# A hybrid decoder step: GpSimd sums squares over partitions for the norms of four tiles

## The chip, the cores and the metric

The kernel runs on one NeuronCore of a Trainium2 chip, in one launch. The metric is the device time of that launch in microseconds; the median of three runs of the kernel before is 1374.43 us (1374.01 to 1375.48).

## The reference, cut to what matters

One layer is applied to a prompt of 2048 tokens and to 8 decode sequences of 4 tokens. The model width is 1024. What is computed, shortened:

```python
h = _rmsnorm(x, norm_g)                       # over the 1024 features of a token
q, f, i, g_a, u, g_b, m_a, m_b = split(h @ w_in)
o, s_new = _hgrn2_chunked(q, k, v, logf, s0)  # 4 heads of 128, chunks of 32, a 128x128 state each
y_a = (_rmsnorm(o, hgrn_norm_g) * silu(g_a)) @ w_proj_a
y_b = (w_pool(pooled means of u) * pool_scale * silu(g_b)) @ w_proj_b
out = x + (sigmoid(m_a) * y_a + sigmoid(m_b) * y_b) @ w_out
y   = _rmsnorm(out, final_norm_g)             # again over 1024 features
```

`_rmsnorm` multiplies by the reciprocal root of the mean of squares. The first and the last of these norms are the ones that the change touches.

## The kernel before

**Tiles.** Tokens lie on the free axis, features on the 128 partitions. The 2080 tokens (2048 of the prompt, then the 32 decode tokens) are cut into five tiles of 416 columns. A tile has 8 blocks of 128 features, so a sum over 1024 features is a sum over 8 blocks and then over 128 partitions, for each of 416 columns.

**Units.** For each tile a loop over 56 units (`UNITS`) runs, the slots s = 0 to 55: 16 for the four heads (f, q, i, g), 8 for pooling (u, b), then gate blocks ma and mb and projections y (slots 24 to 47), then 8 output blocks. Each unit is 24 matmuls of 128x128 by 128x416 into an accumulator Z (four banks, used in turn): the fp32 product is made as three products of a high part and a low part, `three` at L516 to L521. In the y units TensorE makes two accumulators, ya and yb, of 12 matmuls each. Every engine has its own program, written out by hand in slots, and the engines meet through semaphores only; an engine that waits holds all that stands behind it in its program.

**Weights.** SP fetches the weight block of slot s + 2 when VectorE has made the low part of slot s (L415); ScalarE copies the high part, VectorE subtracts to make the low part, both three slots ahead (L793, L1035). TensorE waits for the low part (L712).

**The input's norm, for the next tile.** In slots 28 to 42 ScalarE squares the next tile's 8 blocks (L798) and GpSimd adds them in `xacc` (`x_sum`, L1538). At slot 44 VectorE folds the 128 partitions to 64 and splits the sum into a high and a low part stacked in one tile (`fold_squares`, L1423, four operations). At slot 46 (`XNORM`) TensorE multiplies this by a matrix of ones (L608), which gives every partition the whole sum, in PSUM bank B4; ScalarE makes exp(-0.5 ln(.)) of it (`x_norm`, L807), and from slot 47 VectorE applies it (`h_block`). For tile 0 the sum is made differently (`x_squares`, L775).

**The output's norm, of the tile before.** `y_sum` (L1544) adds the squares of 8 output blocks on GpSimd, the last of them in slot 0 of the next tile. VectorE folds at slot 2 (`y_split`), TensorE multiplies by ones at slot 4 (`y_squares`, L630, into B5), ScalarE makes the root at slot 4 behind the decays of head 0 (`y_norm`, L980), and VectorE applies it at slots 5, 6, 7 and 9 (`output`). The last tile's own output has another path at the end.

**GpSimd's other work.** It adds the two gated projections of each block (`merged`, L1592 to L1596, in the slot after each y unit), and makes the window sums of the pooling (`windows`, from slot 17). ScalarE waits for `merged` to make mhi, VectorE waits for mhi to make mlo.

**SP's queue.** Weights, inputs, outputs and a transposing round trip of keys and values through DRAM (`values_out`, `keys_out`, `values_in`, `keys_in`) go through SP in the order of its program. In slot 6 of the last tile it also fetches the decode states and the pooling history (L423 to L432), after a wait for `ysplit`, because the states take the place of the squares.

Of the kernel before, what the change touches and what calls it, by code (L numbers as in the profile page):

```python
# [19 lines left out]
F32 = mybir.dt.float32  # L20
# [5 lines left out]
P = 128  # L26
# [55 lines left out]
for _s in range(NU):  # L82
    for _h in range(H):
        if _s == 4 * _h + 12:
            B5_USES.append(("ssq", _h))
        if _s == 4 * _h + 7:
            B4_USES.append(("scores", _h))
        if _s == 4 * _h + 9:
            B5_USES.append(("o", _h))
    if _s == XNORM:  # L90
        B4_USES.append(("xssq", 0))
B5_USES.append(("yssq", 0))

# [18 lines left out]
RC_FIRST = G + 1  # L112
YNORM = 4
SPLIT_SOONER = [4 * _h + 5 for _h in range(H)]
# [3 lines left out]
def step_kernel(nc, xT, w_all, consts, w_pool, s_in, buf_in, yT, sp_out, pp_out, ss_out, ps_out):  # L118
    with ExitStack() as ctx:
# [154 lines left out]
        def sem(name):  # L274
# [12 lines left out]
        p_done, o_done, ssq_done, mix_done = sem("p_done"), sem("o_done"), sem("ssq_done"), sem("mix_done")  # L287
        xssq_done, yssq_done = sem("xssq_done"), sem("yssq_done")

# [16 lines left out]
        v_scaled, v_kept, vtm_landed = sem("v_scaled"), sem("v_kept"), sem("vtm_landed")  # L306
        ssplit, xsplit, ysplit = sem("ssplit"), sem("xsplit"), sem("ysplit")
        halves_added, xfolded, yfolded = sem("halves_added"), sem("xfolded"), sem("yfolded")
        ssplit_hi, xsplit_hi, ysplit_hi = sem("ssplit_hi"), sem("xsplit_hi"), sem("ysplit_hi")

        k_made, win_made, merged = sem("k_made"), sem("win_made"), sem("merged")
        xacc_made, yacc_made, masks = sem("xacc_made"), sem("yacc_made"), sem("masks")
        smasks, so_done, so_made, kh_made, split_k, split_v = (sem("smasks"), sem("so_done"), sem("so_made"), sem("kh_made"),
                                                               sem("split_k"),
# [73 lines left out]
        def _(sp):  # L388
# [13 lines left out]
            def tile(t, last):  # L402
                for s in range(NU):
# [19 lines left out]
                    if s == 6 and last:  # L423

                        sp.wait_ge(ysplit, t)
                        sp.dma_start(s0[0][:], s_in[0]).then_inc(s0_landed[0], 16)

                        sp.wait_ge(acc_done, t * NA)
                        sp.dma_start(s0[1][:], s_in[1]).then_inc(s0_landed[1], 16)

                        sp.wait_ge(h32_made, (TILES - 1) * KD)
                        sp.dma_start(exts[:, :, :, 0:BUF], buf_in).then_inc(buf_landed, 16)  # L432
# [82 lines left out]
        def _(pe):  # L515
# [7 lines left out]
            def small(t, last, s):  # L523
# [65 lines left out]
                if s in MIX_SLOT:  # L589
# [10 lines left out]
                    else:  # L600
                        pe.wait_ge(ybm_made, nth(t, G, g - 2))
                    three((B7, B6)[g % 2][:, 0:T], (wph[:, g, :], wplo[:, g, :]),
                          (pooled_hi[g % 2][:], pooled_lo[g % 2][:]), True, True).then_inc(mix_done, 1)
                if s == XNORM and not last:

                    pe.wait_ge(b4_read, b4_done(t, "xssq", 0) - 1)
                    pe.wait_ge(xsplit, t + 1)
                    pe.matmul(B4[:, 0:T], ones_r[:], sqh[:], start=True, stop=True).then_inc(xssq_done, 1)  # L608
                if s == YNORM and not first(t):
                    y_squares(t - 1, False)  # L610

# [17 lines left out]

            def y_squares(t, last):  # L630

                pe.wait_ge(ysplit, t + 1)
                pe.wait_ge(b5_read, b5_done(t, "yssq", 0) - 1)
                if not last:
                    pe.matmul(B5[:, 0:T], ones_r[:], sqh[:], start=True, stop=True).then_inc(yssq_done, 1)
                else:
                    pe.wait_ge(ybm_made, nth(t, G, G - 1))
                    for bank, c in zip((B5, B6), TAIL):
                        pe.matmul(bank[:, c], ones_r[:], sqh[:, c], start=True, stop=False)
                        pe.matmul(bank[:, c], ones_r[:], sql["y"][:, c], start=False, stop=False)  # L640
                    for i, (bank, c) in enumerate(zip((B5, B6), TAIL)):
                        pe.wait_ge(tail_squared, i + 1)
                        pe.matmul(bank[:, c], ones_r[:].bitcast(F32), ysq[(KD - 1) % 2][:, c], start=False,
                                  stop=True).then_inc(tail_summed, 1)

# [54 lines left out]
            def tile(t, last):  # L700
# [37 lines left out]
                if last:  # L738
                    y_squares(t, True)

# [51 lines left out]
        def _(act):  # L792
# [13 lines left out]

            def x_norm(value, out):  # L807

                act.wait_ge(xssq_done, value)
                act.activation(out[:], B4[:, 0:T], ACT.Ln, bias=eps_t[:], scale=1.0 / D).then_inc(b4_read, 1)  # L810

            def x_norm_exp(value, b4_value, out):
                act.wait_ge(b4_read, b4_value)
                act.activation(out[:], out[:], ACT.Exp, scale=-0.5).then_inc(xrs_made, 1)

# [42 lines left out]
            def tile(t, last):  # L858
                for s in range(NU):
# [94 lines left out]
                    if s == XNORM and not last:  # L954
                        act.preload_act_table_set(LN_EXP)
                        x_norm(t + 2, xrs)
                        x_norm_exp(t + 2, b4_done(t, "xssq", 0), xrs)
                    if kind == "y":
# [21 lines left out]
            def y_norm(t):  # L980

                act.wait_ge(yssq_done, t + 1)
                act.activation(yrs[:], B5[:, 0:T], ACT.Ln, bias=eps_t[:], scale=1.0 / D).then_inc(b5_read, 1)
                act.wait_ge(b5_read, b5_done(t, "yssq", 0))
                act.activation(yrs[:], yrs[:], ACT.Exp, scale=-0.5).then_inc(yrs_made, 1)
# [34 lines left out]
            for n in range(3, FIRST):  # L1020
                if n >= RING:
                    act.wait_ge(acc_done, n - RING + 1)
                split(0, n)
            x_norm(1, xrs0)
            x_norm_exp(1, 1, xrs0)
            act.wait_ge(lb_made, LB_STEPS)
# [7 lines left out]
        def _(dve):  # L1034
# [220 lines left out]
            def tile(t, last):  # L1255
                for s in range(NU):
# [14 lines left out]
                    if s == 50 and first(t):  # L1271
                        for v in vms:
                            dve.memset(v[:].bitcast(F32), 0.0)
                    if s == YNORM - 2 and not first(t):
                        y_split(t - 1, False)
                    if s in MIX_SLOT:
# [10 lines left out]
                    if s % 4 == 2 and 10 <= s <= 22:  # L1287
                        h = (s - 10) // 4
                        dve.wait_ge(osq_made, nth(t, H, h))

                        if h:
                            dve.wait_ge(ssq_done, nth(t, H, h - 1))
                        elif not first(t):
                            dve.wait_ge(yssq_done, t)
                        if first(t) or last:
                            split_squares(osq, "head", (ssplit_hi, ssplit), nth(t, H, h))
                        else:
                            dve.tensor_tensor(osq[LOWER], osq[LOWER], rst[LOWER], ALU.add).then_inc(halves_added, 1)
                            dve.wait_ge(halves_added, (t - 1) * H + h + 1)
                            stack_squares(osq, (ssplit_hi, ssplit), nth(t, H, h))  # L1300
                    if s == XNORM - 2 and not last:
                        dve.wait_ge(xacc_made, nth(t, KD - 1, KD - 2))
                        dve.wait_ge(ssq_done, nth(t, H, H - 1))
                        fold_squares(xacc, xsq[0], (xsplit_hi, xsplit), t + 1, xfolded)
                    for h in range(H):
# [91 lines left out]
                if last:  # L1397
                    y_split(t, True)
                    dve.wait_ge(acc_done, acc_ready(t, "out", KD - 1))
                    for c in TAIL:  # L1400
                        dve.tensor_tensor(xres[:, KD - 1, c], z_bank("out", KD - 1)[:, c], xres[:, KD - 1, c],
                                          ALU.add).then_inc(tail_made, 1)
                    output(t, range(KD))

            def y_split(t, last):

                dve.wait_ge(yacc_made, nth(t, KD - 1, KD - 3 if last else KD - 2))
                if last:
                    dve.wait_ge(ssq_done, nth(t, H, H - 1))
                else:  # L1410
                    dve.wait_ge(xssq_done, t + 2)
                if last:
                    split_squares(yacc, "y", (ysplit_hi, ysplit), t + 1)
                else:
                    fold_squares(yacc, ysq[0], (ysplit_hi, ysplit), t + 1, yfolded)

            def stack_squares(src, made, value):
# [3 lines left out]
                dve.tensor_tensor(sqh[UPPER], src[LOWER], sqh[LOWER].bitcast(F32), ALU.subtract).then_inc(made[1], 1)  # L1421

            def fold_squares(src, other, made, value, folded):  # L1423

                dve.tensor_copy(other[LOWER], src[UPPER]).then_inc(folded, 1)
                dve.wait_ge(folded, 2 * value - 1)
                dve.tensor_tensor(src[LOWER], src[LOWER], other[LOWER], ALU.add).then_inc(folded, 1)
                dve.wait_ge(folded, 2 * value)
                stack_squares(src, made, value)

# [98 lines left out]
        def _(pool):  # L1529
# [54 lines left out]
            def tile(t, last):  # L1584
                for s in range(NU):
                    if s == 0 and not first(t):
                        y_sum(t - 1, KD - 1)
                    for g in range(G):
                        if s == 17 + 2 * g:
                            windows(t, last, g)  # L1590
# [6 lines left out]
                    if s in XSQ_SLOT and not last and XSQ_SLOT[s]:  # L1597
                        x_sum(t, XSQ_SLOT[s])
                    if kind == "out" and j:
                        y_sum(t, j)  # L1600
# [105 lines left out]
```

## Time and profile before

| | us |
|---|---|
| median of three runs (lowest, highest) | 1374.43 (1374.01, 1375.48) |
| profiled execution: span, first to last instruction | 1372.1 |
| TensorE busy | 1359.5 (99%) |
| VectorE busy | 932.0 (68%) |
| ScalarE busy | 685.6 (50%) |
| GpSimd busy | 198.4 (14%) |

The profiled execution's span leaves out what lies around the first and the last instruction of the launch; the median of the runs has it. Times on the time lines count from the start of the span. A tile takes about 269 us, and where one tile is shown the others repeat it. Matmuls overlap each other, so the duration of one is longer than its distance to the next.

### The profile page before, as it was taken

Reading aid. Unit: us, or ns where it says so; the run is one execution under the profiler, and the core shown is the slowest. Engines: PE = TensorE matmul, PEld = TensorE weight load, DVE = VectorE, ACT = ScalarE, POOL = GpSimd, SP = SyncE. Lnnn points to the kernel's source line nnn. Section 1 sums busy time; section 2 is a strip of 40 time slices with the busy share of each in tenths; the row PEclk is TensorE's granted clock in tenths of the full one; section 3 lists DMA queues with packets and bytes.
Section 4 is the critical chain, followed back from the end, with each engine's and each line's share of the span. In section 5 each row is a group of like instructions: output and inputs, shape, how many; then the busy total and the mean of one; then the engine's idle time right before and its main releaser. Section 6 shows DMA issues by size and latency. Waiting matters only on the chain.

```text
span 1372.1 us, 21266 instructions
## 1 busy us (share of the span) xinstructions
PE 1359.5 (99%) x8272; PEld 1345.2 (98%) x8272; DVE 932.0 (68%) x1642; ACT 685.6 (50%) x992; POOL 198.4 (14%) x200
## 2 busy tenths in 40 slices
PE   9999999999999999999999999999999999999997
PEld 7999999999999999999999999999999999999997
DVE  7899655668975456788844567987445689964443
ACT  6565444355664344556643445665433556653332
POOL 2003021110031211001212110012220200130001
PEclk9999999999999999999999999999999999999999
DMA  6544533246535333465363335653532476534338
GB/s 207 140 131 127 208 122 122 94 130 200 143 108 212 118 123 107 129 193 147 98 222 110 121 110 144 171 156 126 189 122 96 136 170 205 178 108 173 118 100 94
DMA packets 140259, 195.91 MB, mean 143 GB/s; under 512 B 83712, under 2 KB 100480, under 8 KB 138496
## 3 DMA queue, kind: packets, MB, share of 16 engines
q1 hardware_dynamic: 140160, 194.56, 47.1%
q8 instruction: 66, 1.08, 0.3%
q14 instruction: 33, 0.27, 0.1%
HBM read 174.91 MB, written 19.61 MB: 142 GB/s over the span
## 4 chain that ended last, share of the span: by engine, by line
PE 92%; DVE 5%; DMA 1%; issue 1%; ACT 1%; SPq 0%; DVEq 0%; ACTq 0%
PE Z L519 29%; PE Z L521 28%; PE Z L520 28%; DVE wlo L1038 1%; DMA wraw<-w_all 1%; PE B L575 1%; PE B L668 1%; PE B L658 1%; PE B L552 0%; DVE xres L1441 0%; DVE snew L1198 0%; DVE h_b L1078 0%; PE B L519 0%; PE B L521 0%; PE B L520 0%
## 5 line engine op out<-in xcount | busy, mean ns | idle before, releaser
L1038 DVE TENSOR_TENSOR wlo<-wraw,whi 128x1024 fp32r<-128x1024 f32 x280 | 367.0, 1311 | 299.7 <-ACT whi L796 299.5
L519 PE MATMUL Z<-hhi,whi 128*128 128x416 f32 x1576 | 552.7, 351 | 0.0
L520 PE MATMUL Z<-hlo,whi 128*128 128x416 f32 x1576 | 549.4, 349 | 0.0
L521 PE MATMUL Z<-hhi,wlo 128*128 128x416 f32 x1576 | 549.4, 349 | 0.0
L796 ACT ACTIVATE whi<-wraw 128x1024 fp32r<-128x1024 f32 x280 | 295.9, 1057 | 425.2 <-PE Z L521 353.0
L519 PEld LDWEIGHTS Z<-hhi,whi 128*128 128x128 f32 x1576 | 296.0, 188 | 0.9 <-issue 0.6
L520 PEld LDWEIGHTS Z<-hlo,whi 128*128 128x128 f32 x1576 | 296.0, 188 | 0.5
L521 PEld LDWEIGHTS Z<-hhi,wlo 128*128 128x128 f32 x1576 | 295.9, 188 | 0.3
L521 PE MATMUL Z<-mhi,wlo 128*128 128x416 f32 x320 | 112.3, 351 | 0.0
L520 PE MATMUL Z<-mlo,whi 128*128 128x416 f32 x320 | 111.9, 350 | 0.0
L519 PE MATMUL Z<-mhi,whi 128*128 128x416 f32 x320 | 111.5, 348 | 0.0
L520 PE MATMUL Z<-ylo,whi 128*128 128x416 f32 x320 | 111.5, 348 | 0.0
L519 PE MATMUL Z<-yhi,whi 128*128 128x416 f32 x320 | 111.5, 348 | 0.0
L521 PE MATMUL Z<-yhi,wlo 128*128 128x416 f32 x320 | 111.5, 348 | 0.0
L1574 POOL TENSOR_TENSOR pa<-ext 128x430 f32<-128x430 f32 (+1 forms) x20 | 27.2, 1360 | 526.2 <-ACT ext L918 304.4
L1596 POOL TENSOR_TENSOR mA<-mA,mB 128x416 f32<-128x416 f32 x40 | 43.5, 1088 | 344.0 <-DVE mB L1241 344.0
L1241 DVE TENSOR_TENSOR mB<-Z,gB 128x416 f32<-128x416 f32 x40 | 23.7, 592 | 58.6 <-PE Z L521 58.3
L520 PEld LDWEIGHTS Z<-mlo,whi 128*128 128x128 f32 x320 | 60.1, 188 | 0.6
L519 PEld LDWEIGHTS Z<-mhi,whi 128*128 128x128 f32 x320 | 60.1, 188 | 0.1
L521 PEld LDWEIGHTS Z<-mhi,wlo 128*128 128x128 f32 x320 | 60.1, 188 | 0.0
L520 PEld LDWEIGHTS Z<-ylo,whi 128*128 128x128 f32 x320 | 60.1, 188 | 0.0
L521 PEld LDWEIGHTS Z<-yhi,wlo 128*128 128x128 f32 x320 | 60.1, 188 | 0.0
(252 smaller groups left out, 1555.2 us busy)
## 6 DMA issues: line engine op xcount, KB each, us to landing
wraw<-w_all SPq DMA_DIRECT2D x280, 512.0 KB, 3.5
xres<-xT SPq DMA_DIRECT2D x5, 1664.0 KB, 7.5
xin<-xT SPq DMA_DIRECT2D x4, 1664.0 KB, 7.8
yT<-xres SPq DMA_DIRECT2D x4, 1664.0 KB, 8.9
v_blocks<-h_vt SPq DMA_DIRECT2D x80, 52.0 KB, 3.1
vtm<-v_blocks SPq DMA_DIRECT2D x20, 192.0 KB, 3.9
ktm<-k_blocks SPq DMA_DIRECT2D x20, 192.0 KB, 3.6
k_blocks<-kt SPq DMA_DIRECT2D x64, 52.0 KB, 1.9
```

What stands on the lines that cost most here:

```text
L519: pe.matmul(out, wh, xh, start=first, stop=False)
L520: pe.matmul(out, wh, xl, start=False, stop=False)
L521: return pe.matmul(out, wl, xh, start=False, stop=final)
L575: mm = pe.matmul(B6[:, g * P:(g + 1) * P], ktm[:, g, :], vtm[:, g, :], start=True, stop=True)
L658: pe.matmul(B5[:, c], vtm[:, g, :], at_sb[:, c], start=(g == 0), stop=False, skip_group_check=True)
L668: pe.matmul(B5[:, g * P:(g + 1) * P], s_all[:, g, :], q4[h % 2][:, g].rearrange("p j n -> p (j n)"), start=False, stop=False, skip_group_c ...
L796: act.activation(whi[n % RING][:], raw(t, n)[:], ACT.Copy).then_inc(whi_made, 1)
L1038: dve.tensor_tensor(wlo[n % RING][:], raw(t, n)[:], whi[n % RING][:].bitcast(F32), ALU.subtract).then_inc(wlo_made, 1)
L1241: dve.tensor_tensor(out[j % 2][:], z_bank(acc, j)[:, 0:T], gate[j % 3][:], ALU.mult).then_inc(z_sem(acc, j), 1)
L1574: pool.tensor_tensor(wins(level)(first, BUF + n), a, b, ALU.add).then_inc(win_made, 1)
L1596: pool.tensor_tensor(mA[j % 2][:], mA[j % 2][:], mB[j % 2][:], ALU.add).then_inc(merged, 1)
```

## The change

In tiles 0 to 3 the folding on VectorE and the product with ones on TensorE go, for both norms. GpSimd sums over partitions instead, with one `partition_all_reduce` each: for the next tile's input right behind the last `x_sum` (slot 42), for the output right behind the last `y_sum` (slot 0 of the next tile). ScalarE's Ln and Exp read that result from SBUF. The first tile's input norm and the last tile's output norm stay as they were. With the old semaphores gone, SP's wait ahead of the decode states is now for `yln_made`, the Ln of the output norm of the tile before, and VectorE's waits for `ssq_done` are counted anew. Cut to what acts:

```diff
@@ sync
-                        sp.wait_ge(ysplit, t)
+                        sp.wait_ge(yln_made, t)
                         sp.dma_start(s0[0][:], s_in[0]).then_inc(s0_landed[0], 16)
@@ tensor
-                if s == XNORM and not last:
-                    pe.wait_ge(b4_read, b4_done(t, "xssq", 0) - 1)
-                    pe.wait_ge(xsplit, t + 1)
-                    pe.matmul(B4[:, 0:T], ones_r[:], sqh[:], start=True, stop=True).then_inc(xssq_done, 1)
-                if s == YNORM and not first(t):
-                    y_squares(t - 1, False)
@@ scalar, x_norm
+                act.wait_ge(xall_made, value)
+                act.activation(xrs[:], xrs[:], ACT.Ln, bias=eps_t[:], scale=1.0 / D).then_inc(xln_made, 1)
+                act.wait_ge(xln_made, value)
+                act.activation(xrs[:], xrs[:], ACT.Exp, scale=-0.5).then_inc(xrs_made, 1)
@@ scalar, y_norm
-                act.wait_ge(yssq_done, t + 1)
-                act.activation(yrs[:], B5[:, 0:T], ACT.Ln, bias=eps_t[:], scale=1.0 / D).then_inc(b5_read, 1)
+                act.wait_ge(yall_made, t + 1)
+                act.activation(yrs[:], yrs[:], ACT.Ln, bias=eps_t[:], scale=1.0 / D).then_inc(yln_made, 1)
@@ vector, tile
-                    if s == YNORM - 2 and not first(t):
-                        y_split(t - 1, False)
-                        if h:
-                            dve.wait_ge(ssq_done, nth(t, H, h - 1))
-                        elif not first(t):
-                            dve.wait_ge(yssq_done, t)
+                        if h or t:
+                            dve.wait_ge(ssq_done, t * H + h)
-                    if s == XNORM - 2 and not last:
-                        dve.wait_ge(xacc_made, nth(t, KD - 1, KD - 2))
-                        dve.wait_ge(ssq_done, nth(t, H, H - 1))
-                        fold_squares(xacc, xsq[0], (xsplit_hi, xsplit), t + 1, xfolded)
@@ gpsimd, tile
                     if s == 0 and not first(t):
                         y_sum(t - 1, KD - 1)
+                        pool.wait_ge(yacc_made, nth(t - 1, KD - 1, KD - 2))
+                        pool.partition_all_reduce(yrs[:], yacc[:], P, bass.bass_isa.ReduceOp.add).then_inc(yall_made, 1)
                     if s in XSQ_SLOT and not last and XSQ_SLOT[s]:
                         x_sum(t, XSQ_SLOT[s])
+                        if XSQ_SLOT[s] == KD - 1:
+                            pool.wait_ge(xacc_made, nth(t, KD - 1, KD - 2))
+                            pool.partition_all_reduce(xrs[:], xacc[:], P, bass.bass_isa.ReduceOp.add).then_inc(xall_made, 1)
```

## Rows read from the trace of the kernel before

**Rows 1.** The page: span, and each engine's busy time, share and instructions.

```profile
span 1372.1 us, 21266 instructions
PE 1359.5 (99%) x8272; PEld 1345.2 (98%) x8272; DVE 932.0 (68%) x1642; ACT 685.6 (50%) x992; POOL 198.4 (14%) x200
```

**Rows 2.** Waits of TensorE's matmuls, longest first: total, times, longest; two of four.

```profile
PE B L784 <- DVE ones_r L1450: 2.7, 1, 2.7
PE B L615 <- DVE vms L1351: 0.6, 1, 0.6
...
```

**Rows 3.** Groups by line, TensorE: busy us, mean ns, idle before; the removed products.

```profile
L635 PE MATMUL B<-sqh,ones_r 128*128 128x416 f32 x4 | 1.4, 356 | 0.0
L608 PE MATMUL B<-sqh,ones_r 128*128 128x416 f32 x4 | 1.4, 352 | 0.0
```

**Rows 4.** Time line of TensorE around L608 in tile 1: start, duration, instruction.

```profile
503.76 0.35 PE L608 MATMUL B<-sqh,ones_r 128*128 128x416 f32 x1
503.95 0.35 PE L519 MATMUL Z<-yhi,whi 128*128 128x416 f32 x1
```

**Rows 5.** Groups by line, VectorE: the longest of the four folding operations.

```profile
L1421 DVE TENSOR_TENSOR sqh<-xacc,sqh 64x416 fp32r<-64x416 f32 x4 | 2.3, 586 | 0.1
```

**Rows 6.** Time line of GpSimd in tile 1: last input sum, then merge 5.

```profile
488.03 1.28 POOL L1542 TENSOR_TENSOR xacc<-xacc,xsq 128x416 f32<-128x416 f32 x1 [4.71 <-ACT xsq L804]
495.67 1.09 POOL L1596 TENSOR_TENSOR mA<-mA,mB 128x416 f32<-128x416 f32 x1 [6.37 <-DVE mB L1241]
```

**Rows 7.** Page, DMA issues (KB, us to landing); then the landing line of L490.

```profile
wraw<-w_all SPq DMA_DIRECT2D x280, 512.0 KB, 3.5
...
DMA to landing us min/median/max: 2.5/3.6/4.1
```

**Rows 8.** Time line of ScalarE in tile 1, from mhi of block 5.

```profile
496.80 0.56 ACT L960 ACTIVATE mhi<-mA 128x416 fp32r<-128x416 f32 x1 [0.73 <-POOL mA L1596]
499.48 1.06 ACT L796 ACTIVATE whi<-wraw 128x1024 fp32r<-128x1024 f32 x1 [2.13 <-PE Z L521]
500.45 0.50 ACT L825 ACTIVATE gA<-Z 128x416 f32<-128x416 f32 x1
```

**Rows 9.** Time line of TensorE in tile 1: first matmul of y block 7.

```profile
508.43 0.35 PE L519 MATMUL Z<-yhi,whi 128*128 128x416 f32 x1
```

**Rows 10.** Time line of GpSimd: last output sum of tile 1, next window.

```profile
554.35 1.08 POOL L1548 TENSOR_TENSOR yacc<-yacc,ysq 128x416 f32<-128x416 f32 x1 [2.25 <-ACT ysq L991]
642.23 0.95 POOL L1574 TENSOR_TENSOR pa<-ext 128x430 f32<-128x430 f32 x1 [86.79 <-ACT ext L918]
```

**Rows 11.** Time lines of ScalarE and VectorE in tile 2: output Ln, first pooling mean.

```profile
573.66 0.59 ACT L983 ACTIVATE yrs<-B,eps_t 128x416 f32<-128x416 f32 x1
...
647.35 0.16 DVE L1222 TENSOR_TENSOR ptmp<-pa,rc 128x15 f32<-128x15 f32 x1
```

**Rows 12.** Time line of SP's queue, last tile: issue start, issue time.

```profile
1103.19 0.43 SPq L426 DMA_DIRECT2D s<-s_in  x1
...
1104.92 6.77 SPq L469 DMA_DIRECT2D v_blocks<-h_vt  x4
1111.73 1.97 SPq L416 DMA_DIRECT2D wraw<-w_all  x1
1114.36 1.92 SPq L481 DMA_DIRECT2D k_blocks<-kt  x4
...
1118.30 0.37 SPq L490 DMA_DIRECT2D ktm<-k_blocks  x1
```

**Rows 13.** Time lines of ScalarE and TensorE, last tile: Ln, value split, products.

```profile
1111.65 0.59 ACT L983 ACTIVATE yrs<-B,eps_t 128x416 f32<-128x416 f32 x1
1123.13 0.29 ACT L845 ACTIVATE vs<-vtm 32x128 fp32r<-32x128 f32 x1
...
1124.34 0.83 PE L575 MATMUL B<-vtm,ktm 128*128 128x128 f32 x6
1125.05 0.50 PE L615 MATMUL B<-vms,ks 96*128 96x512 f32 x1
```

More of the change, by code:

```diff
@@ L89 @@
             B5_USES.append(("o", _h))
-    if _s == XNORM:
-        B4_USES.append(("xssq", 0))
-B5_USES.append(("yssq", 0))
 C_NG, C_GN, C_PS, C_FG, C_LB = 0, 8, 9, 13, 21
@@ L112 @@
 RC_FIRST = G + 1
-YNORM = 4
 SPLIT_SOONER = [4 * _h + 5 for _h in range(H)]
@@ L287, in step_kernel @@
         p_done, o_done, ssq_done, mix_done = sem("p_done"), sem("o_done"), sem("ssq_done"), sem("mix_done")
-        xssq_done, yssq_done = sem("xssq_done"), sem("yssq_done")
+        xssq_done = sem("xssq_done")
         whi_made, sq_made, sg_made, sb_made = sem("whi_made"), sem("sq_made"), sem("sg_made"), sem("sb_made")
@@ L306, in step_kernel @@
         v_scaled, v_kept, vtm_landed = sem("v_scaled"), sem("v_kept"), sem("vtm_landed")
-        ssplit, xsplit, ysplit = sem("ssplit"), sem("xsplit"), sem("ysplit")
-        halves_added, xfolded, yfolded = sem("halves_added"), sem("xfolded"), sem("yfolded")
-        ssplit_hi, xsplit_hi, ysplit_hi = sem("ssplit_hi"), sem("xsplit_hi"), sem("ysplit_hi")
+        ssplit, ysplit = sem("ssplit"), sem("ysplit")
+        halves_added = sem("halves_added")
+        ssplit_hi, ysplit_hi = sem("ssplit_hi"), sem("ysplit_hi")
         k_made, win_made, merged = sem("k_made"), sem("win_made"), sem("merged")
         xacc_made, yacc_made, masks = sem("xacc_made"), sem("yacc_made"), sem("masks")
+        xall_made, yall_made, xln_made, yln_made = sem("xall_made"), sem("yall_made"), sem("xln_made"), sem("yln_made")
         smasks, so_done, so_made, kh_made, split_k, split_v = (sem("smasks"), sem("so_done"), sem("so_made"), sem("kh_made"),
@@ L628, in sample_states, with y_squares @@
                 mm.then_inc(so_done, 1)
[L630 to L644, printed above, removed]
+            def y_squares(t):
+                pe.wait_ge(ysplit, 1)
+                pe.wait_ge(b5_read, b5_done(t, "ssq", H - 1))
+                pe.wait_ge(ybm_made, nth(t, G, G - 1))
+                for bank, c in zip((B5, B6), TAIL):
+                    pe.matmul(bank[:, c], ones_r[:], sqh[:, c], start=True, stop=False)
+                    pe.matmul(bank[:, c], ones_r[:], sql["y"][:, c], start=False, stop=False)
+                for i, (bank, c) in enumerate(zip((B5, B6), TAIL)):
+                    pe.wait_ge(tail_squared, i + 1)
+                    pe.matmul(bank[:, c], ones_r[:].bitcast(F32), ysq[(KD - 1) % 2][:, c], start=False,
+                              stop=True).then_inc(tail_summed, 1)
             def sum_squares(bank, what, final=True):
@@ L738, in tile @@
                 if last:
-                    y_squares(t, True)
+                    y_squares(t)
             def first_unit():
@@ L805, in x_square, with first_norm, x_norm @@
                                ACT.Square).then_inc(xsq_made, 1)
[L807 to L814, printed above, removed]
+            def first_norm():
+                act.wait_ge(xssq_done, 1)
+                act.activation(xrs0[:], B4[:, 0:T], ACT.Ln, bias=eps_t[:], scale=1.0 / D).then_inc(b4_read, 1)
+                act.wait_ge(b4_read, 1)
+                act.activation(xrs0[:], xrs0[:], ACT.Exp, scale=-0.5).then_inc(xrs_made, 1)
+            def x_norm(value):
+                act.wait_ge(xall_made, value)
+                act.activation(xrs[:], xrs[:], ACT.Ln, bias=eps_t[:], scale=1.0 / D).then_inc(xln_made, 1)
+                act.wait_ge(xln_made, value)
+                act.activation(xrs[:], xrs[:], ACT.Exp, scale=-0.5).then_inc(xrs_made, 1)
             def h_hi(value, k):
@@ L955, in tile @@
                         act.preload_act_table_set(LN_EXP)
-                        x_norm(t + 2, xrs)
-                        x_norm_exp(t + 2, b4_done(t, "xssq", 0), xrs)
+                        x_norm(t + 1)
                     if kind == "y":
@@ L980, in y_norm @@
             def y_norm(t):
-                act.wait_ge(yssq_done, t + 1)
-                act.activation(yrs[:], B5[:, 0:T], ACT.Ln, bias=eps_t[:], scale=1.0 / D).then_inc(b5_read, 1)
-                act.wait_ge(b5_read, b5_done(t, "yssq", 0))
+                act.wait_ge(yall_made, t + 1)
+                act.activation(yrs[:], yrs[:], ACT.Ln, bias=eps_t[:], scale=1.0 / D).then_inc(yln_made, 1)
+                act.wait_ge(yln_made, t + 1)
                 act.activation(yrs[:], yrs[:], ACT.Exp, scale=-0.5).then_inc(yrs_made, 1)
@@ L1023, in _ @@
                 split(0, n)
-            x_norm(1, xrs0)
-            x_norm_exp(1, 1, xrs0)
+            first_norm()
             act.wait_ge(lb_made, LB_STEPS)
@@ L1397, in tile @@
                 if last:
-                    y_split(t, True)
+                    y_split(t)
                     dve.wait_ge(acc_done, acc_ready(t, "out", KD - 1))
@@ L1403, in tile, with y_split @@
                     output(t, range(KD))
[L1405 to L1415, printed above, removed]
+            def y_split(t):
+                dve.wait_ge(yacc_made, nth(t, KD - 1, KD - 3))
+                dve.wait_ge(ssq_done, nth(t, H, H - 1))
+                split_squares(yacc, "y", (ysplit_hi, ysplit), 1)
             def stack_squares(src, made, value):
@@ L1421, in stack_squares @@
                 dve.tensor_tensor(sqh[UPPER], src[LOWER], sqh[LOWER].bitcast(F32), ALU.subtract).then_inc(made[1], 1)
[L1423 to L1429, printed above, removed]
             def split_squares(src, what, made, value):
```

## The prediction

> **What bounds the kernel now.** I read the busy shares first: TensorE is busy 99% of the span [rows 1]. That alone could hide waiting, so the waits of TensorE came next: its longest is 2.7 us, before the first matmul of the launch, and the three others last 0.6 us or less [rows 2]. So TensorE hardly ever waits; the time is the sum of what it is given. Work taken from VectorE, ScalarE or GpSimd is worth nothing by itself, work taken from TensorE is worth what it occupies there, and any wait that reaches TensorE is paid in full. Then I read the removed products [rows 3, 4], and last the time lines around the places where the new instructions and the new wait stand.
>
> **What goes.** Eight products with ones leave TensorE, four at L608 and four at L635 [rows 3]. The listed 352 to 356 ns is a pipelined duration; the price is the distance to the next matmul: the product starts at 503.76 us and the next at 503.95 us [rows 4], 0.19 us. Eight times 0.19 is 1.5 us, 0.11% of the median. No more than this can be gained, because TensorE did not wait for the sums before either. VectorE loses four short operations at each of the eight places, the longest 0.59 us [rows 5]; that lies beside TensorE's work and counts as nothing. ScalarE keeps its Ln and Exp, from another source: nothing. The semaphores that TensorE and VectorE no longer wait on were early already: nothing.
>
> **What comes on GpSimd, for the input.** No row shows an all-reduce over partitions, so I bound it. Below: one pass over 128x416 takes GpSimd 1.09 us [rows 6]. Above: seven halvings of 128 partitions and seven steps to spread the result, each such a pass, 15.3 us. I take the middle, seven passes, 7.6 us, as a chain over partitions can overlap its steps. Alternating between two kinds of instruction may cost a pause before each; the trace has none, so its ends are 0 and the 3.5 us in which 512 KB reach the core [rows 7]; I take 1.3 us, about one more pass. One all-reduce with a pause on either side then holds GpSimd 10.2 us, between 1.1 and 22.3 us.
>
> Its cover: the last partial sum ends at 488.03 + 1.28 = 489.31 us, and GpSimd's next instruction, the merge of block 5, starts at 495.67 us [rows 6]. So with 10.2 us this merge comes 3.8 us late. Queued behind it: ScalarE waits for it to make mhi, and behind that in ScalarE's order stand the weight copy at 499.48 and the sigmoid at 500.45 us [rows 8]; VectorE waits too, for mhi, with the low part of that weight block behind it. The first of these that TensorE needs is the sigmoid: it frees the accumulator (they go round in four) that y block 7 opens at 508.43 us [rows 9]. Back from there by 0.50, 1.06, 0.56 and 1.09 us [rows 6, 8], the merge may start as late as 505.2 us. The cover is 505.2 - 489.3 = 15.9 us, and 10.2 us fits: nothing on TensorE. Each microsecond beyond costs four, one per tile.
>
> GPSIMD Engine Reference of the Trainium skill, section 2.1, says that the first call to freshly loaded GpSimd code pays a load of about 6 us (5.95 measured), which the profile doesn't show as an instruction. No run here shows it; if both switches paid it, an estimate by that page is 7.6 + 11.9 = 19.5 us, 3.6 us over the cover and 14 us more on the time, a case of rival 2 below.
>
> **For the output.** The last partial sum ends at 554.35 + 1.08 = 555.43 us [rows 10] and ScalarE's Ln, which now waits for the all-reduce, starts at 573.66 us [rows 11]: 18.2 us of cover for 7.6 + 1.3 us. GpSimd's next work is the first window at 642.23 us, read by VectorE at 647.35 us [rows 10, 11]; a pause of up to 4 us there is covered. Nothing.
>
> **The wait that is moved.** In the last tile SP waited for ysplit before it fetched the decode states; now it waits for yln_made, the end of ScalarE's Ln. Before, the first state load is issued at 1103.19 us [rows 12]. The Ln runs 1111.65 to 1112.24 us [rows 13], placed there by ScalarE's order behind the decays, so GpSimd can't make it earlier. SP stands still for 9.1 us, and everything behind is held: two state loads, the pooling history, the writing of v_blocks, a weight block, k_blocks, and the reads back of vtm and ktm [rows 12]. The end of that chain: ktm issued at 1118.30 us, with 2.5 to 4.1 us to landing, median 3.6 [rows 7, 12], so there at 1121.9; TensorE uses it at 1124.34 us [rows 13]. About 2.4 us are spare.
>
> How much of the 9.1 us arrives? At the least, with the queue empty: v_blocks issues in the 1.9 us that k_blocks takes instead of 6.77 us, and the weight block at once; then k_blocks starts at about 1116.5 us, ktm 3.9 us later (1114.36 to 1118.30) at 1120.4, landing at 1124.0: TensorE waits 0 to 1 us, the latter if vtm and the split of its values (1123.13 to 1125.05 us) [rows 13] come last. At the most, with the queue as full as before: v_blocks ends at 1120.8, the weight block at 1122.8, ktm starts at 1126.7 and lands at 1130.3: 6 us. The long issue of v_blocks stood right behind the two states and the history; the same three stand right ahead again, so I take the upper end, less one microsecond because the weight block issued just ahead of them will by then have landed: 5 us, once. It is not absorbed later, since TensorE has nothing to catch up with.
>
> **Sum.** The profiled execution has a span of 1372.1 us [rows 1], the median of the three runs is 1374.43 us; 2.3 us lie around the span and stay. 1374.4 - 1.5 + 5.0 = 1377.9 us, 1376 to 1380 us by the stall. What a measurement can tell from no change is about 0.2%, here 1371.7 to 1377.2 us.
>
> **Rivals.**
> 1. No new wait reaches TensorE, so it is not slower. Place: the vtm and ktm products of the last tile; it decides if the held SP chain is less than 2.4 us later there. For: the queue is emptier at 1112 than at 1103 us. Against: the history load, whose issue lies right ahead of the long one, comes again. 1374.4 - 1.5 = 1372.9 us, up to 1375.5.
> 2. GpSimd is late for the merge in all four tiles: it decides at 15.9 us. For: two pauses and an operation of unknown length in a place with only 6.4 us of true idleness. Against: the middle estimate fits. With the upper ends, 22.3 us, it is 6.4 us x 4 = 26 us, 1404 us; the case spans 1380 to 1410 us.
> 3. The all-reduce works through its columns one after another and takes tens of microseconds. Each 10 us past the cover would be 40 us on the input's side, and past some 27 us (18.2 and about 9 us of weights ahead) 40 us on the output's: 1450 us and more. Against: GpSimd's adds here take 1.09 us for 416 columns [rows 6], 2.6 ns each. GPSIMD Engine Reference of the Trainium skill, section 3.2, has 247,699 ns for a partition-axis reduce of 2048 columns; scaled to 416 that is an estimate of 50 us, and some 1600 us here. It is another operation, and no run here shows it.
>
> **How the numbers follow.** Forecast 0.36 (of it 0.08 with a stall of under 4.3 us, inside the 0.2%), rival 1 0.22, rival 2 0.32, rival 3 0.07, and 0.03 for a gain beyond the 1.5 us that I can't account for. Faster 0.03; same 0.22 + 0.08 = 0.30; slower 0.28 + 0.32 + 0.07 = 0.67. The range, 1372.5 to 1410 us, takes in rival 1 and rival 2 and leaves out rival 3 and the unexplained gain. The forecast's own range is 1376 to 1380 us.
>
> **What would show it.** Right: no waits of TensorE in tiles 0 to 3, one of about 5 us at L575's products or L615's in the last tile, state loads issued after yrs's Ln, the all-reduce under 10 us. Wrong: TensorE waiting on Z near the y blocks of every tile (rival 2 or 3), a merge that starts more than 10 us late, or no wait at all in the last tile (rival 1).

## The result and the profile after

The changed kernel takes 1385.77 us (median of 4 runs, 1385.23 to 1386.56) beside 1374.37 us: a ratio of 1.0084, 95% interval 1.0072 to 1.0096. It is 11.4 us slower; the profiled execution's span grew by the same, from 1372.1 to 1383.5 us. The waits of TensorE's matmuls (in all, times, longest) answer to [rows 2]:

```profile
PE B L572 <- ACT so L869: 6.3, 1, 6.3
PE Z L516 <- ACT gA L817: 3.8, 4, 1.4
PE B L771 <- DVE ones_r L1418: 2.7, 1, 2.7
PE B L605 <- DVE vms L1333: 0.7, 2, 0.4
PE B L630 <- ACT ysq L962: 0.4, 1, 0.4
```

Two are new. One stands once, ahead of the products of vtm and ktm (L572, before L575), 6.3 us. The other stands four times, where y block 7 opens an accumulator that ScalarE's sigmoid (`gA`) frees. GpSimd's time line in tile 1 answers to [rows 6]:

```profile
488.85 1.28 POOL L1510 TENSOR_TENSOR xacc<-xacc,xsq 128x416 f32<-128x416 f32 x1 [4.71 <-ACT xsq L791]
496.34 2.71 POOL L1571 PARTITION_ALL_REDUCE xsq<-xacc  x1 [6.21 <-issue]
506.89 1.07 POOL L1566 TENSOR_TENSOR mA<-mA,mB 128x416 f32<-128x416 f32 x1 [7.84 <-issue]
```

The all-reduce itself takes 2.71 us. Ahead of it GpSimd is idle for 6.21 us, and for 7.84 us ahead of the merge, though the data of both were there: the profile puts both down to issue. What stands in these gaps is in the rows of the two lines on GpSimd's own queue (durations, first and last start):

```profile
L1571 POOLq MODIFY_POOL_CONFIG  x8: 9/9/9, 219.9 to 1029.7; - x8
L1566 POOLq MODIFY_POOL_CONFIG  x8: 98/98/98, 228.8 to 1038.2; - x8
```

Eight each, two for each of the four changes of kind. In tile 0 the first is at 219.9 us, where the last sum ends, and the first ahead of the merge at 228.8 us, where the all-reduce ends. By their name these rows are orders to change the engine's configuration; the next instruction starts 6 to 8 us later. The all-reduce for the output (L1557) has the same idle time ahead of it, 23.4 us in four, but nothing waits for it: the Ln behind it still starts where the decays leave ScalarE, and the first window after it is not late. GpSimd's time line in tile 2 shows both, and the row below it the orders ahead of the windows on GpSimd's queue:

```profile
563.04 2.71 POOL L1557 PARTITION_ALL_REDUCE yrs<-yacc  x1 [5.91 <-issue]
643.72 0.94 POOL L1542 TENSOR_TENSOR pa<-ext 128x430 f32<-128x430 f32 x1 [77.97 <-ACT ext L910]
```

```profile
L1542 POOLq MODIFY_POOL_CONFIG  x8: 98/98/98, 297.2 to 1104.8; - x8
```

The first of these orders, at 297.2 us, stands where the output's all-reduce of tile 0 ends (294.51 + 2.71 us), some 77 us ahead of the window. The window's idle time ends with ScalarE's copy and with no pause behind it. So the change ahead of it was done while GpSimd had nothing else to do: it does not wait for the next instruction's data.

SP's queue in the last tile answers to [rows 12]:

```profile
1115.47 0.33 SPq L423 DMA_DIRECT2D s<-s_in  x1
...
1117.11 7.01 SPq L466 DMA_DIRECT2D v_blocks<-h_vt  x4
1124.16 0.49 SPq L413 DMA_DIRECT2D wraw<-w_all  x1
1124.76 2.03 SPq L478 DMA_DIRECT2D k_blocks<-kt  x4
...
1129.72 0.37 SPq L487 DMA_DIRECT2D ktm<-k_blocks  x1
```

From the first state load to ktm it takes 14.3 us, 15.1 before: 0.9 us of the 9.1 us are caught up. TensorE stands still from its last matmul at 1127.12 us, as its time line shows:

```profile
1127.12 0.35 PE L518 MATMUL Z<-hhi,wlo 128*128 128x416 f32 x1
1133.81 1.62 PE L572 MATMUL B<-vtm,ktm 128*128 128x128 f32 x6 [6.34 <-ACT so L869]
1135.76 0.79 PE L605 MATMUL B<-vms,ks 96*128 96x512 f32 x1 [0.33 <-DVE vms L1333]
1136.36 0.55 PE L516 MATMUL Z<-hhi,whi 128*128 128x416 f32 x1
1136.70 0.55 PE L517 MATMUL Z<-hlo,whi 128*128 128x416 f32 x1
```

The matmuls behind the wait are slower too: 0.34 us from one to the next in place of 0.19, the group at L572 takes 1.62 us and not 0.83 us as in [rows 13]. The windows around it (length, busy time and count of TensorE, weight loads, VectorE, ScalarE and GpSimd, granted clock, DMA) show why:

```profile
1127.00:1134.00 7.00, 0.66 (x4) 0.34 (x3) 4.31 (x8) 3.64 (x8) 0.00 (x0) 0.81 0.92 268
1134.00:1138.10 4.10, 3.77 (x13) 3.29 (x14) 4.00 (x11) 3.11 (x5) 0.00 (x0) 0.50 0.39 143
1138.10:1142.00 3.90, 3.90 (x24) 3.90 (x23) 3.79 (x8) 0.76 (x2) 0.00 (x0) 1.00 0.68 168
```

After the idle stretch the granted clock is at half, 1.2 of 2.4 GHz, until 1138.1 us.

**Theory.** Two separate costs: the late decode states (the wait at L572 and the clock behind it), and the pauses on both sides of the input's all-reduce, which make merge 5 late in four tiles. The eight removed products are the only gain. **Rivals.** The wait at L572 comes from GpSimd's late sum for the output; or each all-reduce brings its own pause; or a third cost, not seen in the waits, is there.

### The profile page after: what moved, and what is told of

It is laid out like the page before. It is cut to its first block, busy times and chain, and to the rows that moved or that the text cites. A ratio compares the mean times of both kernels' runs of the same rounds, so it can differ in the third digit from the quotient of the medians.

```text
span 1383.5 us, 21242 instructions
## 1 busy us (share of the span) xinstructions
PE 1360.9 (98%) x8264; PEld 1344.8 (97%) x8264; DVE 914.2 (66%) x1610; ACT 683.6 (49%) x992; POOL 219.6 (16%) x208
## 4 chain that ended last, share of the span: by engine, by line
PE 90%; issue 3%; DVE 3%; POOL 1%; ACT 1%; DMA 1%; SPq 1%; DVEq 0%; POOLq 0%; ACTq 0%
PE Z L516 28%; PE Z L518 28%; PE Z L517 28%; PE B L572 1%; PE B L655 1%; PE B L645 1%; POOL xsq L1571 1%; DMA wraw<-w_all 1%; PE B L549 1%; DVE wlo L1028 1%; SPq L466 0%; ACT whi L783 0%; DVE xres L1409 0%; POOL mA L1566 0%; PE B L516 0%
## 5 line engine op out<-in xcount | busy, mean ns | idle before, releaser
L516 PEld LDWEIGHTS Z<-yhi,whi 128*128 128x128 f32 x320 | 60.0, 188 | 5.1 <-issue 5.1
L1510 POOL TENSOR_TENSOR xacc<-xacc,xsq 128x416 f32<-128x416 f32 x28 | 42.3, 1510 | 113.7 <-ACT xsq L791 113.7
```

The lines of the kernel that those rows point to most:

```text
L516: pe.matmul(out, wh, xh, start=first, stop=False)
L1510: pool.tensor_tensor(xacc[:], xacc[:], xsq[k % 2][:], ALU.add).then_inc(xacc_made, 1)
```

## The experiments

**The states early again** (in the changed kernel)

```diff
-                        sp.wait_ge(yln_made, t)
+                        sp.wait_ge(yacc_made, t * (KD - 1))
```

> The changed kernel, with one edit: in the last tile SP waits for the last partial sum of the output's squares (yacc_made) and not for the Ln (yln_made) before it loads the decode states. Theory: the late states cost one wait of TensorE at L572 (6.3 us in the changed kernel's trace), a short one behind it and some 2 us of lower clock after it. All go: no wait at L572, 1385.8 - 8.8 = 1377 us; the four waits of about 1 us at y block 7 stay. Rival (the wait at L572 comes from GpSimd's late sum for the output, not from SP's order): the wait and the time stay, 1385.8 us.

Measured: 1377.79 us, ratio 1.0025 (1.0015 to 1.0035), 8.0 us less than the changed kernel. The wait at L572 is down to 0.2 us, those at y block 7 stay:

```profile
PE Z L516 <- ACT gA L817: 4.9, 4, 1.6
...
PE B L572 <- DMA ktm<-k_blocks: 0.2, 1, 0.2
```

**The states late in the kernel before**, with no work on GpSimd

```diff
-                        sp.wait_ge(ysplit, t)
+                        sp.wait_ge(b5_read, b5_done(t - 1, "yssq", 0))
```

> The kernel before, with one edit: in the last tile SP waits for the Ln of the output's norm before it loads the decode states, as in the changed kernel; nothing is moved to GpSimd. Theory: a wait of 5 to 7 us at L575's products in the last tile, a fall of the clock behind it, and 1374.4 + 8.8 = 1383 us. Rival (GpSimd's part is needed for it): 1374.4 us, no wait.

Measured: 1382.29 us, ratio 1.0060 (1.0047 to 1.0073), 8.0 us more than the 1374.30 us beside it. The wait is there without any all-reduce, and so is the clock (waits, then windows):

```profile
PE B L575 <- ACT so L877: 5.0, 1, 5.0
```

```profile
1125.00:1130.00 5.00, 0.69 (x3) 0.72 (x4) 4.87 (x9) 2.83 (x8) 0.00 (x0) 0.86 0.80 239
1130.00:1135.00 5.00, 4.76 (x16) 4.22 (x15) 4.93 (x11) 3.48 (x4) 0.00 (x0) 0.50 0.42 121
1135.00:1140.00 5.00, 5.00 (x35) 4.98 (x34) 4.86 (x18) 2.66 (x5) 0.00 (x0) 0.96 0.53 137
```

With these two kernels the first rival falls: SP's order alone costs 8 us, of which 5 to 6.3 us are listed as waiting and the rest passes at the lower clock and in short waits. The wait row names ScalarE's `so`; ktm, the DMA, came last, as the weight load's row in the changed kernel has it.

```profile
PEld B L572 <- DMA ktm<-k_blocks: 6.7, 1, 6.7
```

**The input's all-reduce behind merge 5** (in the changed kernel)

```diff
                         pool.tensor_tensor(mA[j % 2][:], mA[j % 2][:], mB[j % 2][:], ALU.add).then_inc(merged, 1)
+                        if j == 5 and not last:
+                            pool.wait_ge(xacc_made, nth(t, KD - 1, KD - 2))
+                            pool.partition_all_reduce(xrs[:], xacc[:], P, bass.bass_isa.ReduceOp.add).then_inc(xall_made, 1)
                     if s in XSQ_SLOT and not last and XSQ_SLOT[s]:
                         x_sum(t, XSQ_SLOT[s])
-                        if XSQ_SLOT[s] == KD - 1:
-                            pool.wait_ge(xacc_made, nth(t, KD - 1, KD - 2))
-                            pool.partition_all_reduce(xrs[:], xacc[:], P, bass.bass_isa.ReduceOp.add).then_inc(xall_made, 1)
```

> The changed kernel, with one edit: the input's all-reduce stands behind the merge of block 5 instead of ahead of it. Theory: merge 5 is on time again, so the four waits at y block 7 (3.8 us in all) go; the pause of 7.9 us behind the all-reduce now ends some 4 us after merge 6 was wanted, and TensorE needs that one only at the seventh block of the output products, 7 us later. The late states stay: 1385.8 - 4 = 1381.8 us. Rival (merge 6 is as tight as merge 5): waits of 1 us or more per tile at the output products, 1385 us or more.

Measured: 1381.75 us, ratio 1.0055 (1.0042 to 1.0068), 4.0 us less than the changed kernel. None of the waits on `gA` is left. The pauses are the same, in another place:

```profile
495.31 1.09 POOL L1566 TENSOR_TENSOR mA<-mA,mB 128x416 f32<-128x416 f32 x1 [6.37 <-DVE mB L1231]
502.35 2.71 POOL L1569 PARTITION_ALL_REDUCE xsq<-xacc  x1 [5.95 <-issue]
511.82 1.08 POOL L1566 TENSOR_TENSOR mA<-mA,mB 128x416 f32<-128x416 f32 x1 [6.77 <-issue]
```

**Both edits**

> Both edits at once, early states and the input's all-reduce behind merge 5. Theory: TensorE waits nowhere that it did not wait in the kernel before, and the eight removed products are left: 1374.4 - 1.5 = 1372.9 us, ratio 0.9989. If a cost of the change is still unknown: 1374.4 us or more.

Measured: 1373.04 us (11 runs) beside 1374.30 us, ratio 0.9991 (0.9982 to 1.0000). TensorE's waits of over 0.3 us, all of them:

```profile
PE B L771 <- DVE ones_r L1418: 2.7, 1, 2.7
PE B L605 <- DVE vms L1333: 0.6, 1, 0.6
PE B L630 <- ACT ysq L962: 0.4, 1, 0.4
PE Z L516 <- DVE mlo L1236: 0.4, 1, 0.4
```

What is left is 1.3 us faster than before, beside the 1.5 us of eight products; the interval, 0 to 2.5 us, barely tells it from no change. No third cost is needed: 1374.3 - 1.3 + 8.0 (states, as measured in the kernel before) + 4.0 to 4.8 (merge 5) is 1385.0 to 1385.8 us, and 1385.77 was measured. (4.8 us is the kernel with early states less this one, 4.0 us the changed kernel less the third.)

**The input's all-reduce twice in a row** (in the changed kernel)

```diff
+                            pool.partition_all_reduce(xsq[1][:], xacc[:], P, bass.bass_isa.ReduceOp.add)
                             pool.partition_all_reduce(xrs[:], xacc[:], P, bass.bass_isa.ReduceOp.add).then_inc(xall_made, 1)
```

> The changed kernel, with the input's all-reduce issued twice in a row, first into a spare buffer. Theory: the 6.2 and 7.9 us around it belong to the change of kind of instruction, not to the all-reduce, so the second one follows the first at once and costs its own 2.7 us; merge 5 is past its cover already, so TensorE pays it in full in each of four tiles: 1385.8 + 4 x 2.7 = 1396.6 us, some more where the longer waits lower the clock. Rival (each all-reduce has its own pause of some 6 us ahead of it): 1385.8 + 4 x 8.9 = 1421 us or more.

Measured: 1398.99 us beside 1373.46 us, ratio 1.0188 (1.0171 to 1.0205); less the changed kernel's 1.0084 that is 14 us. GpSimd's time line:

```profile
498.17 2.71 POOL L1571 PARTITION_ALL_REDUCE xsq<-xacc  x1 [6.06 <-issue]
500.79 2.82 POOL L1572 PARTITION_ALL_REDUCE xsq<-xacc  x1
510.56 1.06 POOL L1566 TENSOR_TENSOR mA<-mA,mB 128x416 f32<-128x416 f32 x1 [6.95 <-issue]
```

The second one follows at once. So the pause belongs to the change of kind and not to the instruction, and the second rival falls. The listed waits on `gA` grow from 3.8 to 11.3 us, less than 4 x 2.7 us, because the pause behind the second all-reduce is shorter (6.8 to 7.5 us). Most of the rest passes at the lower clock, 0.50 in the second of these windows of tile 1: an estimate from the lengths of the tiles, less their longer waits, is 4 us in tiles 1 to 3. In tile 0 the clock stayed at 1.00 behind a wait of 2.7 us. The last 2 us are not traced to a row.

```profile
512.00:514.00 2.00, 0.30 (x1) 0.33 (x2) 1.41 (x2) 2.00 (x4) 0.00 (x0) 0.92 0.00 0
514.00:516.00 2.00, 2.00 (x7) 1.90 (x7) 1.88 (x3) 1.98 (x3) 0.00 (x0) 0.50 0.26 78
```

**One more all-reduce on either side of the kernel with both edits**: the output's, and then the input's, issued twice.

```diff
+                        pool.partition_all_reduce(ysq[0][:], yacc[:], P, bass.bass_isa.ReduceOp.add)
                         pool.partition_all_reduce(yrs[:], yacc[:], P, bass.bass_isa.ReduceOp.add).then_inc(yall_made, 1)
```

> The kernel with both edits (early states, input's all-reduce behind merge 5), and the output's all-reduce issued twice in a row, first into a spare buffer. Theory: on the output's side 18.2 us are free ahead of the Ln, and 5.9 + 2.7 are used; 2.7 us more change nothing: 1373.0 us. Rival (the output's sum is as tight as the input's): up to 4 x 2.7 us more, 1384 us.

Measured: 1372.69 us, ratio 0.9989 (0.9980 to 0.9998). The output's side has cover to spare. The second edit is that of the kernel above with the line twice, at its new place:

> The kernel with both edits, and the input's all-reduce issued twice in a row. Theory: merge 6 comes 2 to 3 us later than with one; by that kernel's trace the low part of block 6 is ready about 1.2 us before TensorE needs it, so TensorE waits 1 to 1.6 us in each of four tiles: 1377 to 1380 us. Rival (there is cover left): 1373 us.

Measured: 1384.30 us, ratio 1.0078 (1.0064 to 1.0092), more than expected. The second all-reduce took 3.5 us here and in tile 1 merge 6 came 20.1 us after merge 5 began, 3.2 us later than with one. TensorE waits for the low part of block 6 in each tile, by the weight load's rows:

```profile
PEld Z L516 <- DVE mlo L1236: 8.8, 4, 2.4
```

That is 8.8 of the 11.3 us; in two of the four tiles windows behind the wait show a lower clock too (0.59 and 0.87), which the expectation had left out. The 1.2 us to spare were read in one tile; with one all-reduce TensorE already waits 0.4 us in the last of the four. So the input's side has no cover to give away, at either place.

## Why the prediction was right and wrong

**The way and the range** were right: slower, and inside 1372.5 to 1410 us. The forecast itself, 1377.9 us, has 3.5 of the 11.4 us. Two of its terms failed, and the measured time lies in the range because the range took in rival 2.

**The removed products, 1.5 us:** the kernel with both edits is 1.3 us faster (0 to 2.5 us), which agrees; nothing else was gained.

**The pause on GpSimd, taken at 1.3 us, bounded by 0 and 3.5 us: wrong, and this is the step that failed first.** In the changed kernel it is 5.7 to 6.2 us ahead of an all-reduce and 7.8 to 8.1 us ahead of the next merge (6.7 to 8.6 us over the experiments). The upper end came from the landing of a weight block, which has nothing to do with a change of instruction. The all-reduce, taken at 7.6 us between 1.1 and 15.3, is 2.71 us, 6.5 ns a column. The two misses partly cancel, which was luck: 16.8 us from the last sum to the merge, not 10.2, and still inside the 22.3 us of the upper ends. So the sum's "nothing on TensorE" for the input failed, and rival 2, priced but not chosen, is what happened, at its lower edge: 4.0 to 4.8 us of the time. Its deciding point held: 16.8 less the 15.9 us of cover is 0.9 us, and TensorE waits 0.8 us in three tiles and 1.4 us in tile 0, at the instruction and through the sigmoid that the prediction named.

GPSIMD Engine Reference of the Trainium skill, section 2.1, has about 6 us for the first call to freshly loaded code. The trace agrees for the all-reduce, with 5.7 to 6.2 us; the way back to the adds is paid as well and takes longer, up to 8.1 us here. The trace shows the order to change and the pause, not what fills the pause; that it is a load of code is that section's reading.

**The output's side, nothing:** right; even a second all-reduce is hidden.

**The late states, 5.0 us: the mechanism was right and the size was not.** The place costs 8.0 us in each of two pairs of kernels (and 8.7 us between the third kernel tried and the fourth). The term that was missing is the granted clock at half behind the wait: for some 4 us in the changed kernel and some 6 us in the kernel before with late states, by an estimate 2 and 3 us lost, as matmuls go half as fast there. The wait itself was 5.0 us, as forecast, in the latter kernel, where v_blocks took 5.62 us to issue, and 6.3 us in the changed kernel. The microsecond taken off the upper end did not hold there: the weight block was issued in 0.49 us and not in 1.97, but v_blocks took 7.01 us against 6.77, and from k_blocks to ktm 4.96 us passed against 3.94.

**Rival 3,** an all-reduce of tens of microseconds, is excluded by the 2.71 us. **Rival 1** needed the wait in the last tile not to arrive; it arrived.

## What to carry to other kernels

GpSimd paid some 14 us here for going from adds to an all-reduce and back, and 2.7 us for the work: alternate rarely, and put the change where the engine has nothing else due. A semaphore that is removed may have held an order for others: whoever waited for it needs the earliest replacement, not one that is merely later. And where TensorE sets the time, a long wait costs more than its length: 5.0 and 6.3 us of waiting cost 8.0 us, with the slower clock behind them.

## What the runs showed of the hardware that I had not expected

The order that goes with a change between adds and an all-reduce stands where the last instruction ends, without waiting for the data of the next, and the window that came 77 us later showed no pause: idle time hid it. The granted clock stayed at 1.00 through waits of TensorE of 0.8 to 1.4 us, and was at half behind those of 5.0 and 6.3 us; with the all-reduce twice in a row, behind waits of 2.5 to 3.1 us, it was at half in three tiles and at 1.00 in one. And VectorE slowed beside the all-reduce: a weight subtraction took 2.31 us in the changed kernel (2.2 to 2.3 in the four tiles) and 1.23 us just before it; nothing waited for it. VectorE's time line in tile 1, the subtraction alone and then the one beside the all-reduce:

```profile
492.44 1.23 DVE L1028 TENSOR_TENSOR wlo<-wraw,whi 128x1024 fp32r<-128x1024 f32 x1 [3.25 <-ACT whi L783]
...
496.92 2.31 DVE L1028 TENSOR_TENSOR wlo<-wraw,whi 128x1024 fp32r<-128x1024 f32 x1 [0.50 <-ACT whi L783]
```
